# The first slice of an input loaded alone, and four warm-up products fewer, in a hybrid decoder block on eight cores

## The diff under test

The queue issues slice 0 (block 0 with the small constants), waits for its semaphore to show that it has landed, and only then issues slices 1 to 5 and all that follows. The number of warm-up products goes from 14 to 10. Everything else is as before.

```diff
-WARM = 14
+WARM = 10
...
-            for i in range(len(PARTS)):
+            xw_part(0)
+            sp.wait_ge(xw_loaded[0], 16)
+            for i in range(1, len(PARTS)):
                 xw_part(i)
             sp.dma_start(misc[:, :], misc_in).then_inc(misc_done, 16)
             sp.dma_start(w2_sb[:, :], w2_in).then_inc(w2_done, 16)
```

## The program it belongs to

```python
h = rms_norm(x, norm_g[l])
z = h @ w_in[l]
aq, ak, av, ag, bq, bkv, bbg, bg, cu, cg, mg = jnp.split(z, split_at, axis=-1)
...   # differential attention (A), sparse attention (B), pooling mixer (C)
g = jax.nn.sigmoid(mg.reshape(Bn, S, N_BRANCH, D))
merged = g[:, :, 0] * ya + g[:, :, 1] * yb + g[:, :, 2] * yc
x = x + merged @ w_out[l]
```

## The kernel as it stood

| | before |
|---|---|
| time, median of 3 runs | 189.75 us (189.33 to 190.08) |
| span of the profiled execution, slowest core (core 4) | 188.7 us (cores: 185.0 to 188.7) |
| PE (TensorE) busy | 180.1 us, 95% |
| DVE / ACT / POOL busy | 93.9 / 68.1 / 27.9 us |
| moved by DMA | 53.5 MB, mean 284 GB/s |
| chain that ended last | PE 92%, DMA 4% |
| longest waits of TensorE | 2.3 us for hT_hi of slice 0; all others under 1.5 us |
| slice 0 (536 KB), from issue to landing | 6.9 us |
| warm-up products | from 1.45 us, busy to about 6.7 us |

### Profiler output for the unedited kernel

One profiled execution on the slowest core, in us unless ns is written; L12 is line 12 of the kernel. 1 busy time (PEld: TensorE's weight loads), 2 busy tenths in 40 slices (PEclk: granted clock), 3 DMA queues, 4 the chain that ended last, 5 costly groups with the idle time before them and its releaser, 6 DMA issues.

```text
span 188.7 us, 3730 instructions; the slowest of 8 cores (185.0 to 188.7 us)
## 1 busy us (share of the span) xinstructions
PE 180.1 (95%) x1180; PEld 122.8 (65%) x1180; DVE 93.9 (50%) x183; ACT 68.1 (36%) x151; POOL 27.9 (15%) x48
## 2 busy tenths in 40 slices
PE   6599999999999999999998999999999999999893
PEld 6478887756687678878575356346844588944561
DVE  0257874868676867485112898835444000123401
ACT  3276760276343246653106526343050214100000
POOL 5100000343523000050001781010000000010000
PEclk9969999999999999999999999999999999999999
DMA  4999999999369970799999699999999999999912
GB/s 95 234 340 321 349 326 339 337 325 340 130 212 280 304 321 0 215 266 274 361 339 346 222 293 280 308 360 347 328 339 333 342 332 347 342 335 333 350 41 56
DMA packets 8259, 53.51 MB, mean 284 GB/s; under 512 B 944, under 2 KB 1200, under 8 KB 2224
## 3 DMA queue, kind: packets, MB, share of 16 engines
q1 hardware_dynamic: 7792, 52.62, 85.6%
q10 hardware_dynamic: 448, 0.66, 1.1%
HBM read 53.01 MB, written 0.26 MB: 282 GB/s over the span
## 4 chain that ended last, share of the span: by engine, by line
PE 92%; DMA 4%; ACT 1%; issue 1%; DVE 0%; ACTq 0%; DVEq 0%
PE PS L1205 12%; PE PS L1156 10%; PE PS L1383 8%; PE PS L1209 6%; PE PS L1211 6%; PE PS L1210 6%; PE PS L1217 5%; PE PS L1278 5%; PE PS L1281 4%; PE PS L1284 4%; PE PS L1161 4%; PE PS L1172 4%; DMA xw_sb<-xw 4%; PE PS L1166 2%; PE PS L1188 2%; PE PS L1365 2%
## 5 line engine op out<-in xcount | busy, mean ns | idle before, releaser
L1205 PE MATMUL PS<-ring,ho 128*64 128x512 f32 x96 | 22.8, 601 | 0.0
L1156 PE MATMUL PS<-ring,ho 128*64 128x256 f32 x160 | 18.5, 382 | 0.0
L1156 PEld LDWEIGHTS PS<-ring,ho 128*64 128x64 f32 x160 | 11.0, 137 | 6.4 <-issue 1.5
L1383 PE MATMUL PS<-WT,home_h 128*128 128x256 f32 x64 | 14.5, 382 | 0.0
L732 ACT ACTIVATE Pr<-PS,st 128x512 f32<-128x512 f32 x12 | 8.2, 686 | 17.1 <-DVE st L1011 11.6
L547 POOL TENSOR_TENSOR st<-st,half_pow 128x4 f32<-128x4 f32 (+2 forms) x11 | 14.0, 1272 | 1.6
L1383 PEld LDWEIGHTS PS<-WT,home_h 128*128 128x128 f32 x64 | 11.9, 190 | 3.1 <-issue 1.6
L1209 PE MATMUL PS<-kv_hi,hT_hi 128*128 128x512 f32 x32 | 13.0, 406 | 0.0
L815 DVE TENSOR_TENSOR kv_lo<-ring,kv_hi 128x512 fp32r<-128x512 f32 x16 | 10.6, 686 | 4.4 <-ACT kv_hi L630 3.8
L1205 PEld LDWEIGHTS PS<-ring,ho 128*64 128x64 f32 x96 | 6.3, 136 | 10.0 <-issue 9.9
L1211 PE MATMUL PS<-kv_hi,hT_lo 128*128 128x512 f32 x32 | 12.7, 396 | 0.0
(11 more groups left out here) (254 smaller groups left out, 330.1 us busy)
## 6 DMA issues: line engine op xcount, KB each, us to landing
ring<-wst SPq DMA_DIRECT2D x40, 1024.0 KB, 13.2
home_h<-wst SPq DMA_DIRECT2D x3, 1024.0 KB, 16.3
ring<-xw SPq DMA_DIRECT2D x2, 1024.0 KB, 15.5
home_kv<-wst SPq DMA_DIRECT2D x2, 1024.0 KB, 18.9
xw_sb<-xw SPq DMA_DIRECT2D x3, 512.0 KB, 9.7
misc_sb<-misc SPq DMA_DIRECT2D x1, 800.0 KB, 19.1
xw_sb<-xw SPq DMA_DIRECT2D x1, 536.0 KB, 6.9
w_sb<-w SPq DMA_DIRECT2D x1, 256.0 KB, 19.2
```

The costliest lines, as they stand in the source:

```text
L1156: ins = pe.matmul(bank[rows_(m), 0:HB], ho[:, k, HALO:QH], w[:, o:o + HB], start=k == 0, stop=k == NK - 1)
L1205: ins = pe.matmul(bank[rows_(n), :], ho[:, k, HALO:QH], w[:, o:o + BW], start=k == 0, stop=k == NK - 1)
L1383: ins = pe.matmul(PS[:, a, i * AH * Q:(i + 1) * AH * Q], x_, WT[:, t, :, :].rearrange("p h q -> p (h q)"), start=t == 0, stop=t == NT - 1)
```

## On the chip

Slower: a run takes 1.7% more time than it did.

The kernel after takes 192.50 us (191.90 to 193.12, six runs) beside 189.42 us for the kernel before in the same comparison: ratio 1.0166, interval 1.0136 to 1.0196, so 3.1 us slower. The forecast was slower, 190.6 us, with 192.3 as the upper bound.

What follows compares the result with a forecast made beforehand. The prediction took the kernel, where the change acts, as bound first by a transfer, then by TensorE. Its terms, -0.35 + 1.25 = +0.9 us, gave 190.6 us, range 188.9 to 192.3.

Steps and rivals of the forecast that it cites:

- its sum: Whole kernel: -0.35 us for the start of unit 1 and +1.25 us for the low clock, +0.9 us slower.
- the first term: Start of unit 1: near 13.2 instead of 13.55 us, so only 0.35 of the 2.1 us gained is left.
- the second: Unit 1, after TensorE idles 2 to 3 us: low clock costs 1.7 us, three chances in four, +1.25 us.
- Slice 0 alone: First load: without rivals it lands at about 5.8 us, so unit 0 starts near 6.9, 2.1 us earlier.
- Slice 1 was to land near 11.4: Second load: bytes follow at 6.8 instead of 5.1 us, landing near 11.4; unit 1 starts near 13.2.
- The later slices: Loads behind slice 1: over 2 us of slack, cost nothing; all behind is TensorE work that shifts by as much.
- The other side: Kernel start: slice 1 lands by 10.3 us, clock holds, units 0 and 1 join; kernel ends 1.3 us earlier, 188.4.
- the pause: Queue behind slice 0: empty for about 1 us behind 5.8 us, until the next issues bite.

## Looking back

### Why the prediction was wrong in size

The measured outcome is a loss of 3.1 us (189.42 to 192.50 us), and its main cause is the wait in the queue: with it alone, at the old number of warm-up products, the kernel was slower by 1.67% (interval of the ratio 1.0121 to 1.0212), which is the whole loss as far as the intervals tell. The second slice is issued only when the first has landed, on four cores it then takes 5.6 to 6.0 us to land, and the first work that needs it (unit 1, the second group of twelve products) starts at 13.3 to 13.9 us. With idle products in the gap that kept the granted clock at 1.00, the kernel was 0.95% slower than before; that is the late slice by itself. The other 0.7 point is the low clock. The shorter warm-up alone, without the wait, cost 0.57%; beside the wait no further cost can be seen.

The prediction had the direction right, and that a late slice and a low clock decide it. What failed is its sum, -0.35 us for the start of unit 1 and +1.25 us for the low clock. Against the usual execution of the kernel before, the first term has the wrong sign: the late slice alone measured a loss of 0.95%, about 1.8 us, and the low clock then took 0.7 point, about 1.4 us, near its forecast. Against the one profiled execution that the sum was read from, and whose slowest core already carried 1.7 us of low clock, the first term was nearly right (-0.16 us) and the second too small: 2.9 us in place of 1.25.

Point by point:

- Slice 0 alone was to land at about 5.8 and unit 0 to start near 6.9. Right: 5.58 and 6.64 us on the slowest core, where unit 0 ran at full clock, in 3.0 us. (On cores 3 and 5 it ran at half speed, which the late slice 1 hid.)
- Slice 1 was to land near 11.4 and unit 1 to start near 13.2. The numbers fit the slowest core, 11.29 and 13.39 us, but in part by luck. The prediction's own figures (bytes at 6.8 us instead of 5.1, so 1.7 us behind the old 10.16) give about 11.8. And the landing wasn't that late on every core: on four cores slice 1 landed at 8.4 to 8.8 us, on their neighbours at 11.2 to 11.8, a split that the prediction didn't have. On core 7 the 2.4 us gained on unit 0 gave nothing to unit 1, which had started at 13.55 (by the chain) on the slowest core of the profile before.
- From this followed the first term: unit 1 starts 0.35 us earlier, so -0.35. It was taken against one core of one execution. On that core, and on no other of the eight, unit 0 had itself run at a low clock, which had held unit 1 back to 13.55. Two cores of that execution (span, mean granted clock):

```profile
core 4: 188.7 us, clock 0.991
core 7: 188.1 us, clock 1.000
```

That execution took 190.22 us, 0.8 us more than the median of 189.42, while the profiled execution after (192.40 us) is close to its median of 192.50. So the loss of 3.1 us is made up of the 2.2 us between the two profiled executions, those 0.8 us, and 0.1 us from 192.40 to 192.50. In 18 executions of the kernel before, measured later, no core's mean clock on record was below 0.996, and the slowest core took 186.1 to 187.6 us, not 188.7. (A mean clock of 1.000 doesn't quite exclude a slow unit 0, as the last section shows.) Beside those the late slice is no gain: with the clock held at 1.00 the kernel was 0.95% slower.
- TensorE was to idle 2 to 3 us and the clock to fall with three chances in four, for 1.7 us: +1.25. This is the term that was mis-sized between the profiled executions. The gap was 3.7 us on core 7 (the prediction's own starts, 6.9 plus a unit of 2.8 and then 13.2, give 3.5), and unit 1 took 5.45 us instead of 2.80, with 0.23 us more in unit 2: 2.9 us. The 1.7 us came from a unit in which the clock had recovered partway (2.05, 1.53 and 0.93 us for its three groups before; 2.05, 1.71 and 1.71 after). On cores 1, 3 and 5 the unit took 4.5 to 4.6 us, so 1.7 was a fair figure for a late core, and too small for the slowest of eight. All four late cores fell to the low clock, so a chance of three in four for the slowest of them was too low as well. With 2.9 in place of 1.25 the sum would have given 192.3, the upper bound. The starts of unit 2 show the same on the slowest cores: 18.84 - 16.35 = 2.5 us, of which 2.65 are the longer unit 1, less the 0.16 by which it started earlier.
- The length of the gap alone didn't tell whether the clock falls, and the profile before had shown it: core 4 idled 2.3 us ahead of unit 0 and ran it at the low clock, core 7 idled 2.7 us and ran it at full clock (1.17, 0.93 and 0.93 us for its three groups).
- The later slices were to have over 2 us of slack, with all behind it shifting by as much. Right: from unit 2 on 172.4 us before and 172.1 after, and TensorE waited for no later slice.
- The other side, slice 1 landing by 10.3 us, the clock holding and units 0 and 1 joining, came about in its first two steps on the four early cores (8.4 to 8.8 us, unit 1 at full clock), but even there TensorE waited 1.2 to 1.6 us before unit 1, and the slowest core sets the time.

What made slice 1 take so long on half of the cores isn't settled. The traces show that the late core of a pair issued it 0.5 to 0.8 us behind its neighbour, received nearly nothing between 6 and 8 us (0 to 35 GB/s) while the neighbour received 258 to 274, and 195 to 229 GB/s between 8 and 10 while the neighbour received 377 to 393. With the wait alone, and with the gap filled, it was the same in all eight pairs: the core that issued slice 1 later received 2 to 80 GB/s between 6 and 8 us and its neighbour 238 to 291. That fits two cores that compete for one source, with the whole backlog of the earlier one ahead of the later one's first slice, but no run changed one core of a pair alone. The Trainium skill, "Trainium Architecture — The Big Picture", section "What's actually on the chip", names such a source: each pair of cores shares one stack of HBM. The split by neighbouring pairs in every execution after agrees with it.

On core 7 the first bytes of slice 1 came 2.3 us or more behind the issue (issued at 5.66, none before 8.0), on its neighbour within about 1.1 us (issued at 4.87, 90 GB/s between 5.5 and 6.0). The Trainium skill, "DMA: Bandwidth & Descriptors", section "Latency and other measured facts", gives about 600 ns to the first byte and up to 2 us for an HBM access at high load; the neighbour is near the first, the late core nearer the sum of the two, 2.6 us, which is an estimate from that page's figures. The prediction had allowed 1 us for the pause on every core.

On the clock, the granted clock of core 7's stretches is 1.00 or 0.50 wherever the clock doesn't change inside the stretch, the 2.4 and 1.2 GHz levels. The Trainium skill, "TensorE: Matmul & The Clock Gate", section "What's actually happening", lists these two states and says that the gate follows how busy TensorE has been recently; core 7 agrees, with 0.60 and 0.69 where a stretch holds a change (12 to 14 and 18 to 20 us).

### What to carry to other kernels

A transfer that waits for another's landing pays its whole way again: here one slice came 2.4 us earlier on the slowest core (7.99 to 5.58 us) and the next one over 1 us later (10.1 to 11.29), and everything waits for the next one. Before giving one transfer the queue to itself, ask when the second operand of the pipeline lands, on the slowest core and not on the mean one. An idle gap of TensorE at a start costs more than its length, since what follows can run at half clock; size that by the case in which the clock does not recover within the unit, and see whether the profiled execution of the kernel before already carries such a case, by the clocks of all its cores and by its own time beside the median: a gain read against such a core may not be there in the usual execution.

### What the runs showed of the hardware that was not expected

- With all cores starting on the same loads, neighbours did not share evenly: in the profiled execution after, the same 512 KB slice took 3.5 to 3.8 us on cores 0, 4 and 6 and 5.6 to 6.0 us on 1, 3, 5 and 7.
- The time at half clock behind a gap was not one figure: a unit of 2.80 us took 4.5 to 4.6 us on four cores (one before, three after) and 5.45 us on another core after.
- Ten products of no use, 2.4 us of work put in the gap, made the kernel 1.6 us faster than the one with the wait alone: the work behind them ran at full clock and they delayed nothing on the late cores, where TensorE still waited 1.4 to 1.8 us for slice 1.
- The record of the granted clock can't always be trusted in the first 10 us. On core 3 after, two of the three groups of unit 0 in the timeline (start us, busy us):

```profile
6.72 2.05 PE L1280 MATMUL PS<-kv_hi,hT_hi 128*128 128x512 f32 x4 [0.67 <-ACT hT_hi L620]
8.56 1.91 PE L1283 MATMUL PS<-kv_lo,hT_hi 128*128 128x512 f32 x4
```

and the stretch of 8 to 10 us, with the busy times of the engines (the third figure from the end is the granted clock):

```profile
8.00:10.00 2.00, 2.00 (x6) 1.54 (x6) 0.00 (x0) 0.00 (x0) 0.00 (x0) 1.00 0.74 195
```

The stretch says 1.00, yet four products take 1.91 us, as later where it says 0.50, and not 1.09 as at full clock. So at the start the durations of the products tell the clock, not its record. The warm-up itself says the same: its ten products took 4.6 us on this core, with 1.00 on record, and the same ten took 2.4 us where they filled the gap. And with only the warm-up cut, core 7 had a mean clock of 1.000 on record, though the first two groups of its unit 0 took 2.04 and 1.42 us: such a mean doesn't exclude a slow unit 0.
